# Three spare prefetch slots hold the first up chunks of expert block 16 in place of block 1's

### What is the reference?

```python
def _moe(x, w_router, b_router, w_up, b_up, w_down, b_down):
    logits = x @ w_router + b_router
    top_v, top_i = lax.top_k(logits, TOP_K)          # 4 of 32 experts per row
    gate = jax.nn.softmax(top_v, axis=-1)
    ...
    def expert_block(args):
        xb, e = args
        h = (xb @ w_up[e] + b_up[e]).reshape(MOE_BLOCK, D_FF, 2)
        x_glu = jnp.minimum(h[..., 0], SWIGLU_LIMIT)
        x_lin = jnp.clip(h[..., 1], -SWIGLU_LIMIT, SWIGLU_LIMIT)
        act = x_glu * jax.nn.sigmoid(SWIGLU_ALPHA * x_glu) * (x_lin + 1)
        return act @ w_down[e] + b_down[e]
    ...
```

### What does the change do?

The slots `ahead[0..2]` are loaded at the same place as before, but with up chunks 0 to 2 of block 16. Block 1 takes all its chunks from the ring. When block 16 comes, TensorE reads its first three chunks from `ahead`, and SyncE leaves out the loads of these chunks; `raw[0..2]` are next loaded for block 17, each once block 16 has used its chunk. For this block 16 is written out on TensorE, and blocks 16 and 17 on SyncE, with a loop on either side. The load into `gate_r[0]` moves from behind block 2 to behind block 17.

```diff
+STASH = 16
...
             for l in range(3):
-                sp.dma_start(ahead[l][:], w_up[1, l]).then_inc(ahead_in, 16)
+                sp.dma_start(ahead[l][:], w_up[STASH, l]).then_inc(ahead_in, 16)
...
-                    if not first and isinstance(i, int) and i == 2 and l < 3:
+                    if not first and isinstance(i, int) and i == STASH and l < 3:
                         continue
                     sp.wait_ge(tiles_done, TB + l + 1 if first else TB + 12 * i - 16 + l + 1)
                     if first:
-                        src = w_up[2, l] if l < 3 else w_up[1, l]
+                        src = w_up[1, l]
...
             body(1, True)
             body(2, False)
-            sp.dma_start(gate_r[0][:], A["w_ple_chunks"][1]).then_inc(ple_in, 16)
             end = sp.value_load(tabN[0:1, 0:1], min_val=NEXP, max_val=NEXP + MAXOVER)
             nb = sp.value_load(tabN[0:1, 1:2], min_val=NEXP - PEEL, max_val=NEXP + MAXOVER - PEEL) + PEEL
-            with sp.Fori(PEEL, end) as i:
+            with sp.Fori(PEEL, STASH) as i:
+                body(i, False)
+            body(STASH, False)
+            body(STASH + 1, False)
+            sp.dma_start(gate_r[0][:], A["w_ple_chunks"][1]).then_inc(ple_in, 16)
+            with sp.Fori(STASH + 2, end) as i:
                 body(i, False)
...
-            def body(i, first):
+            def body(i, first, late=False):
+                stash = isinstance(i, int) and i == STASH
                 for l in range(UPC):
-                    if not first:
-                        pe.wait_ge(landed[l], 16 * (used[l] - lead[l]) + 16 * i + 16)
-                    elif l < 3:
+                    if stash and l < 3:
                         pe.wait_ge(ahead_in, 48)
                     else:
-                        pe.wait_ge(landed[l], 16 * used[l] + 32)
+                        pe.wait_ge(landed[l], 16 * (used[l] - (lead[l] if late else 0)) + 16 * i + 16)
...
-                    up_chunk(l, xT1 if first else xT, ahead[l] if first and l < 3 else raw[l])
+                    up_chunk(l, xT1 if first else xT, ahead[l] if stash and l < 3 else raw[l])
...
-            with pe.Fori(PEEL, end) as i:
+            with pe.Fori(PEEL, STASH) as i:
                 body(i, False)
+            body(STASH, False)
+            with pe.Fori(STASH + 1, end) as i:
+                body(i, False, True)
```

### What does the profiler show before the change?

The page is one execution under the profiler, slowest core; times in us unless marked ns, Lnnn a source line. Parts: engine busy times, 40 slices in busy tenths (PEclk is TensorE's granted clock), DMA queues, the critical chain, the costliest instruction groups (busy, mean ns, idle before and its releaser), DMA issues.

```text
span 1556.6 us, 38297 instructions
## 1 busy us (share of the span) xinstructions
PE 1500.9 (96%) x16286; PEld 848.6 (55%) x16286; DVE 713.2 (46%) x1601; ACT 242.9 (16%) x443; POOL 96.0 (6%) x128
## 2 busy tenths in 40 slices
PE   8999999999999999999999999999999999999788
PEld 7999999998443334433443333343333343333387
DVE  5367333444454345543445433444433344545354
ACT  5433322232100000000000000000000000001244
POOL 0000000000000000110010100001010001010000
PEclk9999999999999999999999999999999999999989
DMA  8411222353989999999999999999999999999801
GB/s 261 152 59 51 83 82 84 137 202 119 388 345 393 393 402 406 394 397 395 400 396 387 399 384 392 396 394 395 383 392 382 391 394 398 386 393 400 304 28 45
DMA packets 80394, 474.10 MB, mean 305 GB/s; under 512 B 13694, under 2 KB 18406, under 8 KB 27236
## 3 DMA queue, kind: packets, MB, share of 16 engines
q1 hardware_dynamic: 73188, 455.68, 74.4%
q0 software_dynamic: 7056, 17.56, 4.7%
q10 hardware_dynamic: 96, 0.07, 0.0%
HBM read 460.62 MB, written 20.88 MB: 309 GB/s over the span
## 4 chain that ended last, share of the span: by engine, by line
PE 56%; DMA 35%; SPq 3%; DVE 3%; ACT 1%; issue 1%; DVEq 0%; ACTq 0%
DMA raw<-w_up 32%; PE ps L2186 21%; PE ps L1837 10%; PE ps L2196 9%; PE ps L2027 3%; SPq L598 3%; PE ps L1777 3%; PE ps L1778 2%; PE ps L1779 2%; DMA raw<-w_ple_chunks 2%; PE ps L2183 1%; PE ps L1901 1%; ACT S L797 1%; DVE S L1184 1%; PE ps L2044 0%
## 5 line engine op out<-in xcount | busy, mean ns | idle before, releaser
L2186 PE MATMUL ps<-raw,xT 128*32 128x512 f32 x6072 | 671.1, 595 | 21.8 <-DMA raw<-w_up 21.5
L2186 PEld LDWEIGHTS ps<-raw,xT 128*32 128x32 f32 x6072 | 189.0, 110 | 486.8 <-issue 383.4
L2196 PE MATMUL ps<-raw,acT 128*32 128x256 f32 x6144 | 337.6, 379 | 0.2 <-DMA raw<-w_down_rows 0.2
L2196 PEld LDWEIGHTS ps<-raw,acT 128*32 128x32 f32 x6144 | 200.5, 110 | 144.4 <-issue 17.7
L1574 DVE TENSOR_SCALAR gl<-ps 128x256 f32<-128x256 f32 x96 | 34.8, 418 | 479.7 <-ACT gl L970 479.7
L1607 DVE STREAM_TRANSPOSE acT<-arow 32x192 f32<-32x192 f32 x512 | 189.3, 370 | 7.4
L1598 DVE STREAM_TRANSPOSE xT<-xg 32x256 f32<-32x256 f32 x372 | 161.9, 435 | 15.4 <-DMA xg<-m_rows,ius 9.7
L970 ACT ACTIVATE gl<-ps 128x256 f32<-128x256 f32 x96 | 29.9, 385 | 691.6 <-PE ps L2186 691.6
L1837 PE MATMUL ps<-aTh,wh 128*128 128x272 f32 x512 | 107.4, 291 | 0.0
L1837 PE MATMUL ps<-aTh,wl 128*128 128x272 f32 x512 | 106.0, 289 | 0.0
L1837 PE MATMUL ps<-aTl,wh 128*128 128x272 f32 x512 | 105.6, 288 | 0.0
(11 more groups left out here) (378 smaller groups left out, 1259.9 us busy)
## 6 DMA issues: line engine op xcount, KB each, us to landing
raw<-w_up SPq DMA_DIRECT2D x253, 1024.0 KB, 27.0
raw<-w_down_rows SPq DMA_DIRECT2D x128, 1024.0 KB, 29.1
raw<-w_mix SPq DMA_DIRECT2D x25, 1024.0 KB, 4.9
raw<-w_ple_chunks SPq DMA_DIRECT2D x4, 1024.0 KB, 30.7
ahead<-w_up SPq DMA_DIRECT2D x3, 1024.0 KB, 15.6
xin<-x_prompt SPq DMA_DIRECT2D x4, 512.0 KB, 6.8
hrow<-x_prompt SPq DMA_DIRECT2D x1, 2048.0 KB, 7.8
h_rows<-hrow SPq DMA_DIRECT2D x4, 512.0 KB, 2.6
```

The costliest lines, as they stand in the source:

```text
L2186: ins = mmul(ps[32 * j:32 * j + 32, b, :], xT[:, k, 32 * g:32 * g + 32], w[:, 512 * q:512 * q + 512], start=False, stop=(k == UPC - 1))
L2196: ins = mmul(ps[32 * j:32 * j + 32, bank + b, 0:LB], a, raw[slot][:, D * (k % 2) + LB * q:D * (k % 2) + LB * q + LB], start=(k == 0), stop ...
```

### What were the times without the change?

| what | value |
|---|---|
| time, median of 3 runs | 1559.43 us (1556.39 to 1560.81) |
| the profiled execution's own time; its span | 1558.41 us; 1556.6 us |
| PE busy | 1500.9 us, 96% of the span |
| up matmuls (L2186) from `raw`; of it waiting for `raw<-w_up` loads | 671.1 us busy; 21.5 us idle |
| down matmuls (L2196) | 337.6 us busy; 0.2 us idle |
| HBM read | 460.62 MB, 309 GB/s over the span |
| `raw<-w_up` loads | 253 of 1 MB, median 27.0 us from issue to landing |

### What was expected?

The prediction took weight loads to bound the second half of the experts, so only DMA idle time could be won: 2.7 to 5.3 us, about 4.4, with nothing from TensorE's lead, giving 1555.0 us, range 1552 to 1559.5 us.

### Faster or slower?

About level: a run takes 0.26% less time than it did.

| | before | after |
|---|---|---|
| median of 20 runs each | 1558.51 us (1555.1 to 1561.87) | 1554.39 us (1552.47 to 1557.44) |
| ratio, 95% interval | | 0.9974 (0.9968 to 0.9981) |
| profiled execution: its own time; span | 1558.41 us; 1556.6 us | 1554.18 us; 1552.4 us |
| up matmuls waiting for `raw<-w_up` | 21.5 us | 18.8 us |

The change takes off 4.1 us, 0.26%. First the stretch in which the prediction looked for it: the DMA view of the changed kernel, 428 to 452 us in 40 slices of 0.6 us, which answers to the earlier trace rows.

A forecast was written before the change was run, and what follows sets the result against it.

The forecast's parts named there:

- the experts are bound by their loads in the second half: Second half of expert blocks: TensorE busy 37.8 to 37.9 of 40 us, DMA share 0.99 to 1.00; last byte sets the end.
- 2.7 to 5.3 us to win, about 4.4 us: Near 437 to 444.8 us: an earlier freed ring slot closes the DMA idle time, winning 2.7 to 5.3 us.
- The lower bound: At 442 to 444.8 us: the slowest DMA engine is idle about 2.7 us, all there is if it sets the pace.
- The upper bound: From about 437 to 444.8 us: idle time summed over the slices, about 5.3 us of full rate.
- the second block's first chunks land in time: At block 1: its first chunks take block 2's former place in the queue and should land in time.
- the early chunks give TensorE a lead at block 16: At block 16: TensorE gains 7.9 us, loses some 2.1 us in 40 to loads, so no end moves.
- the strongest way to a slower kernel: Around block 16: nine loads in flight, not twelve; up to 7.9 us lost, about 1564 us; any slowdown given 0.09.
- The stash: Up chunks 0 to 2 of block 16, loaded early into the extra slots: 7.9 us for TensorE, no end moved.

### Why was the prediction right, and what it missed?

The main cause: before the change the DMA engines ran dry for about 5 us near 440 us, because every slot was full and the next load, issued at 443.1 us, waited for the fourth up chunk of the second block. The kernel's end is set by the bytes that these engines have to move, so the idle time was paid for at the end. The change lets the next load start at that block's first chunk, at 435.9 us, and leaves no slice below 287 GB/s there. Putting the wait for the fourth chunk back into the changed kernel brought it from 1554.4 to 1557.0 us (ratio to before 0.9992), and making the wait four chunks longer brought it to 1567.5 us, 13.1 us over the changed kernel, while TensorE waited for nothing near the gap.

- That the experts are bound by their loads in the second half: right. With 16 us of DMA idle time near 440 us TensorE stayed fully busy there and first waited for loads some 100 us later (38.40 of 40 us busy in 540 to 580 us). The Trainium skill ("Perfetto Trace Analysis", Optimization Strategy) advises to look for the gaps on the engine that binds the stretch in question. Here the gap had to be looked for 380 us ahead of the first waits (about 820 us before the change). That it counts from so far ahead is shown by the loads held back near 440 us.
- That there are 2.7 to 5.3 us to win, about 4.4 us: measured 4.1 us, from 1558.51 to 1554.39 us. The lower bound was read as the idle time of the slowest DMA engine, but the view gives only the mean of the 16, and its slice from 443.6 us is busy at nine tenths in the middle of the supposed 2.7 us. The upper bound was the idle time of all together, and this is nearer: each MB missing at 460 us cost about 2.4 us, so the idle time is paid for nearly in full. The kernel before was 1.76 MB behind the changed one at 460 us and ended 4.2 us later in the same two profiles. That the middle of the two bounds came so close is in part luck.
- That the second block's first chunks land in time: right, that block ran its up matmuls in 20.74 us without a wait, as before.
- That the early chunks give TensorE a lead at block 16 that is gone before the last block and moves no end: right. The lead was used up by about 1020 us, 100 us after block 16 began, and with the three slots holding block 8's chunks, where nothing waits yet, the time was 1553.5 us. That the lead went so soon was not broken down further.
- That the strongest way to a slower kernel is a queue that runs dry around block 16, with three slots empty for a block: it happened only as a trace. The DMA share in 860 to 900 us was 0.99 (1.00 before), and 1.01 in 900 to 940 us. With the slots holding block 8's chunks it fell to 0.97 in 620 to 660 us, some 2 us of idle time, against 7.9 us feared. Its sum was a little high: 1559.4 us and 7.9 us, less the 4.4 us won, is 1563 us and not 1564.
- The stash was understood only in part. The prediction took the gain from the earlier release of the slot, and treated the 3 MB loaded early as the same in both kernels. With the three early loads left out and the second block still on the ring, the kernel took 1559.8 us, as long as before the change. So the early loads of the old kernel had brought nothing that could be measured: they moved the idle time from about 431 to 440 us. They pay once they are kept for a block far away.

### What carries over to other kernels?

Where loads set the end, look for idle time of the DMA engines anywhere ahead of the bound stretch, also where compute is full and waits for nothing: here it came back later nearly in full, about 2.4 us for each MB not yet moved (4.2 us for 1.76 MB, 13.8 us for 5.68 MB). Bytes moved by a fixed time showed this better than idle time read from one stretch. Spare memory for early loads paid here when it held data that is used late (block 8 or 16), and not when it held the next block's: buffers that are all full and all needed soon stop the queue. An early load of data needed next may only shift the gap, and a small load that is needed much later (here 1 MB of gate weights, 3.1 us) can fill such a gap by itself.

### What did the hardware show beside this?

The queue does not run dry at once: before the change the rate fell in steps from 341 GB/s at 437 us to 27 GB/s at 442 us, so the engines seem to end up to 5 us apart (the view gives their mean, not single ones), and a gap read only from the slices with zero would have come out at 1.2 us. The refill is quicker: the next load was issued at 443.1 us, and the rate was back at 437 GB/s from 445.4 us.
